# 64 instead of 32 tokens of one tile scattered by GpSimd, and the first head's scatters write instead of add

## The edit

PACKED goes from 32 to 64 and PACKS from 4 to 2: the table in `gates_scratch` is 320 instead of 288 tokens wide, the built one 64 instead of 96, and TensorE, ScalarE and VectorE build four blocks of 16 tokens instead of six. A packed scatter fills its 128 partitions with two times 64 tokens, where it was four times 32, so there are 8 instead of 4 for each head. The scatters of head 0 have no `compute_op`: they write.

```diff
 ADDED, BUILT = 2, 2
-PACKED, PACKS = 32, 4
+PACKED, PACKS = 64, 2
 TA = ADDED * P + PACKED
 TB = P - PACKED
 PACK = PEER_TOPK // PACKS
@@ in add_gates, add(t, head)
         for i in range(head * PEER_TOPK, (head + 1) * PEER_TOPK):
-            pool.engine.indirect_dma_start(gates, bass.IndirectOffsetOnAxis(p.slot_place[t][:, i:i + 1], 0), p.slot_gate[t][:, i:i + 1], None,
-                                           compute_op=ALU.add).then_inc(s.gates_added[t], 16)
+            place = bass.IndirectOffsetOnAxis(p.slot_place[t][:, i:i + 1], 0)
+            if head == 0:
+                step = pool.engine.indirect_dma_start(gates, place, p.slot_gate[t][:, i:i + 1], None)
+            else:
+                step = pool.engine.indirect_dma_start(gates, place, p.slot_gate[t][:, i:i + 1], None, compute_op=ALU.add)
+            step.then_inc(s.gates_added[t], 16)
@@ in add_packed(head): the same with p.packed_place, p.packed_gate and s.gates_added[BUILT]
```

More of the change, by code:

```diff
@@ L1447, in add_packed @@
         for i in range(head * PACK, (head + 1) * PACK):
-            pool.engine.indirect_dma_start(gates, bass.IndirectOffsetOnAxis(p.packed_place[:, i:i + 1], 0), p.packed_gate[:, i:i + 1], None,
-                                           compute_op=ALU.add).then_inc(s.gates_added[BUILT], 16)
+            place = bass.IndirectOffsetOnAxis(p.packed_place[:, i:i + 1], 0)
+            if head == 0:
+                step = pool.engine.indirect_dma_start(gates, place, p.packed_gate[:, i:i + 1], None)
+            else:
+                step = pool.engine.indirect_dma_start(gates, place, p.packed_gate[:, i:i + 1], None, compute_op=ALU.add)
+            step.then_inc(s.gates_added[BUILT], 16)
     ahead, packs_ahead = 3, 5
```

## The computation

```python
def block(xb):                       # cut
    q = (xb @ wq).reshape(t, PEER_HEADS, 2, PEER_DQ // 2)
    s = jnp.einsum('thpd,hpkd->thpk', q, subkeys)
    s_top, i_top = lax.top_k(s, K)   # K = 16
    ...
    e = i1 * N_KEYS + i2             # expert number, i1 = key1, i2 = key2
    g = jax.nn.softmax(c_top, axis=-1)
    ue = jnp.take(u, e, axis=0)
    ve = jnp.take(v, e, axis=0)
    act = gelu(jnp.einsum('thkd,td->thk', ue, xb))
    return jnp.einsum('thk,thkd->td', g * act, ve)
```

## Baseline

| | before |
|---|---|
| time, median of 3 (lowest to highest) | 1975.13 us (1973.18 to 1975.14) |
| the profiled execution's own time | 1975.28 us |
| its span | 1974.0 us |
| TensorE busy | 1952.4 us (99%) |
| VectorE, ScalarE, GpSimd busy | 1198.3, 716.5, 921.5 us |
| chain that ended last | TensorE 93%, VectorE 3% |
| scatters, first start to last start | 453.7 to 1045.9 us |

### One profiled run, no edit

One profiled execution on the slowest core, in us unless ns is written; L12 is line 12 of the kernel. 1 busy time (PEld: TensorE's weight loads), 2 busy tenths in 40 slices (PEclk: granted clock), 3 DMA queues, 4 the chain that ended last, 5 costly groups with the idle time before them and its releaser, 6 DMA issues.

```text
span 1974.0 us, 23682 instructions
## 1 busy us (share of the span) xinstructions
PE 1952.4 (99%) x9095; PEld 1589.3 (81%) x9095; DVE 1198.3 (61%) x2165; ACT 716.5 (36%) x1028; POOL 921.5 (47%) x637
## 2 busy tenths in 40 slices
PE   8999999999999999999999999999999999999999
PEld 7777888888888767888888878888888888777787
DVE  4355442499999672222223588888888874795344
ACT  3345432232333343222223333333333334635452
POOL 1000000006878888888881677776787500720000
PEclk9999999999999999999999999999999999999999
DMA  7543333146666669666668799999999913332122
GB/s 269 171 148 125 133 111 128 44 141 148 145 146 144 143 115 271 144 144 145 147 165 275 261 381 353 377 366 359 354 379 360 386 67 97 86 92 58 46 94 85
DMA packets 183568, 375.23 MB, mean 190 GB/s; under 512 B 61792, under 2 KB 101216, under 8 KB 175008
## 3 DMA queue, kind: packets, MB, share of 16 engines
q1 hardware_dynamic: 109264, 277.03, 41.3%
q0 software_dynamic: 68976, 86.53, 17.1%
q10 hardware_dynamic: 5216, 10.16, 1.4%
HBM read 312.64 MB, written 60.97 MB: 189 GB/s over the span
## 4 chain that ended last, share of the span: by engine, by line
PE 93%; DVE 3%; issue 1%; ACT 1%; DMA 1%; ACTq 0%; SPq 0%; DVEq 0%
PE bank L1598 35%; PE bank L328 17%; PE bank L330 17%; PE bank L329 17%; PE bank L2278 1%; PE bank L1195 1%; PE bank L1478 1%; PE bank L2258 1%; PE bank L550 1%; PE bank L2267 1%; PE bank L570 0%; DVE mix L930 0%; DMA weights_raw<-in_w_in 0%; DMA x<-in_x 0%; PE bank L418 0%
## 5 line engine op out<-in xcount | busy, mean ns | idle before, releaser
L1432 POOL DMA_INDIRECT gates_scratch<-slot_gate,slot_place x256 | 435.2, 1700 | 293.9 <-DVE slot_place L1389 205.7
L1598 PE MATMUL bank<-xn_low,u_high 128*128 128x512 f32 x1024 | 407.0, 397 | 0.0
L1598 PE MATMUL bank<-xn_high,u_high 128*128 128x512 f32 x1024 | 399.2, 390 | 0.0
L1598 PE MATMUL bank<-xn_high,u_low 128*128 128x512 f32 x1024 | 398.2, 389 | 0.0
L1649 DVE TENSOR_TENSOR u_low<-u_raw,u_high 128x1024 fp32r<-128x1024 f32 x128 | 156.5, 1223 | 277.4 <-ACT u_high L1620 272.8
L328 PE MATMUL bank<-v_high,w_high 128*128 128x512 f32 x768 | 299.0, 389 | 1.4 <-DVE v_low L1854 1.4
L329 PE MATMUL bank<-v_low,w_high 128*128 128x512 f32 x768 | 298.8, 389 | 0.0
L330 PE MATMUL bank<-v_high,w_low 128*128 128x512 f32 x768 | 298.8, 389 | 0.0
L321 DVE TENSOR_TENSOR weights_low<-weights_raw,weights_high 128x1024 fp32r<-128x1024 f32 (+1 forms) x105 | 127.6, 1217 | 220.0 <-ACT weights_high L310 220.0
L1738 POOL DMA_INDIRECT row<-in_peer_v,row_places x128 | 185.3, 1448 | 88.6 <-DVE x L1865 55.1
L1636 ACT ACTIVATE hidden<-bank 128x512 f32<-128x512 f32 x128 | 76.5, 598 | 411.0 <-PE bank L1598 319.5
(11 more groups left out here) (342 smaller groups left out, 3067.2 us busy)
## 6 DMA issues: line engine op xcount, KB each, us to landing
u_raw<-in_peer_u SPq DMA_DIRECT2D x128, 512.0 KB
v_raw<-in_peer_v SPq DMA_DIRECT2D x64, 1024.0 KB
weights_raw<-in_w_in SPq DMA_DIRECT2D x62, 512.0 KB, 3.7
hidden_scratch<-hidden SPq DMA_DIRECT2D x128, 192.0 KB
hidden_in<-hidden_scratch SPq DMA_DIRECT2D x32, 768.0 KB
gates_scratch<-nothing POOLq DMA_DIRECT2D x32, 576.0 KB, 3.0
gate_in<-gates_scratch SPq DMA_DIRECT2D x32, 576.0 KB
weights_raw<-in_w_out SPq DMA_DIRECT2D x16, 512.0 KB, 3.8
```

What stands on the lines that cost most here:

```text
L1432: pool.engine.indirect_dma_start(gates, bass.IndirectOffsetOnAxis(p.slot_place[t][:, i:i + 1], 0), p.slot_gate[t][:, i:i + 1], None, compu ...
L1598: step = pe.engine.matmul(m.bank[b][:, :], left[:, k, :], right[:, k, :], start=(done == 0), stop=(done == 3 * KT - 1))
```

## A guess before measuring

The prediction took TensorE, busy 99% of the span, to bound the kernel. It summed 1975 + 28 (TensorE resuming late) + 3 (lower clock) = 2006 us, with 8 in 10 between 1993 and 2031.

## On the chip

Slower: a run takes 1.5% more time than it did.

The changed kernel takes 2003.43 us (median of 4, 2002.19 to 2004.16) where the kernel before, run beside it, takes 1974.46 us (4 runs, 1973.18 to 1975.14). The ratio is 1.0146, with a 95% interval of 1.0133 to 1.0158: slower by 29.0 us.

The account below looks back on a forecast made before the run.

Parts of the forecast that it names:

- TensorE bounds the kernel: TensorE is busy 99% of the span, so only work taken off it and its waits count.
- About 5 us gained from 32 fewer fp16 matmuls: On TensorE, 32 of the 96 fp16 matmuls that build gates go, at 0.15 us each: about 5 us gained.
- 32 more scatters lengthen the chain by 59 us: On GpSimd, 32 more adding scatters at 1.84 us each put 59 us at the end of its chain of scatters.
- writing instead of adding gives 24 back: On GpSimd, 40 scatters write; if that costs the same as a gather without addition, 40 x 0.6 = 24 us come back.
- it ends at 1082.5 us: GpSimd's last scatter ends at 1047.5 + 59 - 24 = 1082.5 us.
- No slack: SyncE waits for all scatters before loading the first gates at 1052.1 us; the next u_raw load is issued only behind that.
- TensorE runs dry after key 123: The blocks of u already loaded, to key 123, feed TensorE until 1066.7 us, now 5 earlier.
- resumes 12 us after the last scatter ends: TensorE resumes at about 1082.5 + 3 + 9 = 1094.5 us instead of 1066.7, 3 being the scatter's landing.
- its 9: The released u_raw load, its landing and the two splits take some 9 us before TensorE resumes.
- A lower clock after the gap costs a few us: On TensorE, a lower clock after the gap could add a few us; 3 in the sum.
- Nothing catches up later: What follows the gap is TensorE-bound and doesn't catch up, so the 28 us of late resumption stay.

## Afterwards

### Why the prediction was right

The main cause of the measured outcome: the change puts 32 more scatters on GpSimd, whose chain of scatters ended only just in time before, and everything that TensorE needs next waits for the end of that chain. With those 32 scatters left out, and all else as changed, the kernel took 1970.3 us instead of 2003.4, below the 1974.5 of the kernel before.

The time came out close, 2003.4 us for a forecast of 2006, and part of that closeness is luck: several terms below were off, in both directions.

- **TensorE bounds the kernel, so only its own work and its waits count.** Right. It is busy for 1947.1 of 2000.9 us, and one new wait of 31.1 us makes the loss.
- **About 5 us gained from 32 fewer fp16 matmuls.** Right: the key blocks show 4.5 us, and the kernel without the 32 extra scatters is 4.3 us faster than before.
- **32 more scatters lengthen the chain by 59 us, and writing instead of adding gives 24 back, so it ends at 1082.5 us.** The end was right, 1079.8 + 1.6 = 1081.4 us, but by luck: its two terms were each too large by some 6 us, and they have opposite signs. With all 64 tokens' scatters adding, the chain (first to last start) was 645.7 us against 592.2 before, 53.5 us more instead of 59; the scatters of the full tiles, which that kernel does not change, took 5 us less there, and no run says why. Writing shortened the chain by 18 us instead of 24: the price of a write was read well from the gathers (a median of 0.96 us), but the remaining additions of the full tiles took 10 us more in all beside the writes.
- **No slack: SyncE waits for all scatters ahead of a load of `u`.** Right in the main. SyncE's queue issues nothing from 1045.6 to 1083.0 us. There was a little slack, an estimated 3 us before SyncE's wait and 6 us more of loaded blocks before TensorE. Shortening the chain of the old kernel by 22 us changed nothing (1974.2 us): from there sooner does not pay, and later costs as soon as those few us are gone.
- **TensorE runs dry after key 123 and resumes 12 us after the last scatter ends.** The terms were mis-sized, and the errors partly cancel. The kernel keeps four raw blocks of `u`, so TensorE ran on through key 124, to 1065.9 us, one block of 5.4 us more than forecast. The last scatter landed 1.5 us after GpSimd was done with it, not 3: the 3 us run from its start. But from SyncE's release to TensorE's restart it took 14.1 us, not 9. The released `u_raw` load took 10.3 us to land, issued behind three loads of the gated group. The forecast showed no row for its 9, and the kernel before would have given more: the same load took 8.3 us there, with 2.1 us of issuing before it and 2.4 us of splits behind it. TensorE resumed at 1097.0 us where 1094.5 had been forecast. The block it began with had begun at 1072.2 us in the kernel before, so it was 25 us late, not 28.
- **A lower clock after the gap costs a few us.** Right in kind, too large in size: the 3 us forecast were 1.8, at a granted clock of 0.50 (1.2 GHz).
- **Nothing catches up later.** Right: TensorE is as busy as before in the product that follows, and the 26.9 us between the spans are 31.1 of gap plus 1.8 of clock less the 6.3 us that it was ahead, within 0.3.

What the forecast left out: a second wait stands right behind the first. When the first load of gates was moved to GpSimd's queue and SyncE's wait three key blocks down, the last `u` loads were issued in time and the kernel was still at 1999.5 us, because VectorE comes to the first gated group one key block later and holds the next split of `u` behind it.

### What to carry to other kernels

When work is moved from the engine that bounds to one that "has time", its busy share (47% here) says nothing; look up when its last piece must be done, and how much slack there is at that point. Here 5 us of TensorE work were bought with 54 us on a chain that had an estimated 9 to spare. In-order queues make such a deadline earlier than the data's own use: a wait placed in the queue that also feeds the critical stream stops that stream. But look at the next in-order engine too before moving the wait: here VectorE's need of the same data stood one block behind, and moving the wait gave back 4 of the 33 us lost. And a part of a change that saves time on such a chain (the writes) shows nothing by itself where the chain is in time, and almost its whole length where it is late; so test it in the place where it matters.

### What the runs showed of the hardware

- An indirect scatter without an addition takes GpSimd a median of 0.96 us for 128 elements of four bytes, with an addition 1.54 us. In the changed kernel those of the full tiles land after medians of 3.1 us (writing) and 3.8 us (adding), the packed ones after 3.2 us either way.
- In a program that has both kinds the adding ones had medians of 1.56 us (the changed kernel, the one of 32 tokens with writes, and the one with 32 scatters left out), in one that has only adding ones 1.54 (the kernel before and 64 tokens all adding). Why wasn't tested. The means of those of the full tiles were 1.72 to 1.73 us in the programs with both kinds and 1.68 and 1.70 us in the two others; they include a few long scatters of up to 5 us, whose number differs from kernel to kernel.
- After a gap of 31 us TensorE ran for 3.6 us at 1.2 GHz, after one of 48 us (all scatters adding) for 3.6 us too, after one of 27 us (first gates loaded from GpSimd's queue) for 5.7 us. So the slow stretch does not grow with the gap here; it cost 1.8 to 2.8 us, little beside the gap itself.
